# Attention values taken by mixing the normalised input rows first and applying the value weights afterwards, with own tokens in strides

## The diff under test

The values of all tokens are no longer projected. The normalised input rows are split into rounded parts, `x_hi` and `x_lo`, and the probabilities into `PT_hi` and `PT_lo`; `keys_mix` multiplies the rows with the probabilities, for eight blocks of 128 features, into `mix_diff` and `mix_fox`, and `value_diff` and `value_fox` apply the value weights to these mixed rows of the own tokens. A core's 64 tokens are now four runs of 16, one in each tile of 128 tokens, so that the part of key tile `i` skips the runs before it, by 16 columns a head and tile. The scores and both gates are interleaved in the order without value tiles. The loads are reordered: the constants come ahead of `own_t`, the own rows `x_own` after the weights of the second key group, the value weights later into other places of the arena, the search weights after `keys_mix` (two chunks) and after the value products (two), and the gathers' ring lies in other places. GpSimd no longer splits value weights.

```diff
-        xT = over("xT", "ring", KD * SEQ, [KD, SEQ])
-        w_hi = [over(f"w_hi{i}", "ring", (2 + i) * KD * W, [KD, W], F32R) for i in range(2)]
-        out_chunk = [over(f"out_chunk{i}", "ring", i * KD * W, [KD, W]) for i in range(2)]
...
+        order += [("forget", 0), ("headT", LAST_HEAD), ("lam", 0)]
+        order += [("score", 0), ("score", 1), ("gate", (0, 0)), ("gate", (0, 1)), ("score", 2), ("mix", 1), ("decay", 0), ("gate", (0, 2)),
+                  ("score", 3), ("gate", (0, 3)), ("score", 4), ("mix", 3), ("gate_read", 0), ("score", 5), ("mix", 4), ("PT", 0),
+                  ("gate", (1, 0)), ("score", 6), ("mix", 5), ("PT", 1), ("gate", (1, 1)), ("score", 7), ("mix", 6), ("PT", 2),
+                  ("gate", (1, 2)), ("mix", 7), ("PT", 3), ("gate", (1, 3)), ("gate_read", 1), ("PT", 4), ("PT", 5), ("PTm", 0)]
+        order += [("keys_mix", f) for f in range(KD)]
+        order += [("value_diff", 0), ("value_fox", 0), ("ydT", 0), ("value_fox", 1), ("yf", 0)]
+        order += [("branch", 0), ("branch", 1), ("merge", 0), ("out", 0), ("h2", 0)]
...
             sp.dma_start(wf[:, :, :], w_kp[:, :, FF:FF + N_FOX]).then_inc(own_in, 16)
-            for i in range(NT):
-                sp.dma_start(xin[i], x[i * P:(i + 1) * P, :]).then_inc(x_in[i], 16)
+            sp.dma_start(xin[META_R][0:STACK, :], meta).then_inc(x_in[META_R], 16)
+            load(chunk[1], landed["FK"], w_in, FK)
             for h in range(2):
                 sp.dma_start(xin[OWN_R][h * OWN:(h + 1) * OWN, :], x_own).then_inc(x_in[OWN_R], 16)
-            sp.dma_start(xin[META_R][0:N_META, :], meta).then_inc(x_in[META_R], 16)
...
+            load(w_q[0], landed["Q"], w_in, DQ)
+            load(w_q[1], landed["Q"], w_in, FQ)
             sp.wait_ge(s["kv_item"], ITEMS)
-            load(0, w_in, DVO)
+            load(w_gate[0][0], landed["GA"], w_in, GATES)
+            sp.wait_ge(s["kv_item"], ITEMS + NT)
+            load(w_value[0], landed["DV"], w_in, DVO)
+            sp.wait_ge(s["q_done"], 1)
+            load(w_gate[0][1], landed["GA"], w_in, GATES + W)
+            load(w_gate[1][0], landed["GB"], w_in, GATES + 2 * W)
             sp.wait_ge(s["kv_item"], 2 * ITEMS)
-            load(1, w_in, FV)
-            sp.wait_ge(s["q_done"], 1)
-            load(2, w_in, GATES)
-            load(3, w_in, GATES + W)
+            load(w_gate[1][1], landed["GB"], w_in, GATES + 3 * W)
+            sp.dma_start(bias, b_gate).then_inc(bias_in, 16)
+            sp.wait_ge(s["dec_ready"], 1)
+            load(w_value[1], landed["FV"], w_in, FV)
...
+            load(w_branch[0], [branch_in[0]] * 2, w_bd, 0, 4)
+            load(w_branch[1], [branch_in[1]] * 2, w_bf, 0, 4)
+            sp.wait_ge(s["gate_mm"], 2)
+            load(out_chunk[0], landed["O"], w_out, 0)
+            load(out_chunk[1], landed["O"], w_out, W)
+            sp.wait_ge(s["ph_fox"], KD)
+            load(pq_chunk[0], landed["PQ0"], w_pq, 0)
+            load(pq_chunk[1], landed["PQ0"], w_pq, W)
...
+            sp.wait_ge(s["yf_psum"], 1)
+            load(pq_chunk[2], landed["PQ1"], w_pq, 2 * W)
+            load(pq_chunk[3], landed["PQ1"], w_pq, 3 * W)
...
-            def PV(t):
-
-                if t == 0:
-                    pe.wait_ge(s["v_copied"], 2 * NT)
-                    pe.wait_ge(s["vm_copied"], 2)
...
+            def keys_mix(f):
+
+                fs = slice(f * P, (f + 1) * P)
+                kinds = ((bank((0, 3)[f % 2])[:, 0:DIFF_ROWS], DIFF_COLS, PT_lo_diff, "ph_diff", "mix_diff_ready"),
+                         (bank(4 + f % 2), FOX_COLS, PT_lo_fox, "ph_fox", "mix_fox_ready"))
+                for kind, (o, cols, low, signal, read) in enumerate(kinds):
+                    if f == 0:
+                        pe.wait_ge(s["PT_high"], (2, 6)[kind])
+                        pe.wait_ge(s["PT_low"], (2, 6)[kind])
+                        pe.wait_ge(s["PTm_low"], 1 + kind)
+                        pe.wait_ge(s["PTm_high"], 2 + 2 * kind)
+                        if kind == 0:
+                            pe.wait_ge(s["gate_read"], 2)
+                            pe.wait_ge(s["xn_ready"], NT)
+                            pe.wait_ge(s["xm_ready"], 1)
+                    if f >= 2:
+                        pe.wait_ge(s[read], f - 1)
+                    for i in range(NT):
+                        out_ = from_block(o, i)
+                        hi, lo = from_block(PT_hi[:, i, cols], i), from_block(low[:, i, :], i)
+                        mm(out_, x_hi[:, i, fs], hi, start=(i == 0), stop=False)
+                        mm(out_, x_hi[:, i, fs], lo, start=False, stop=False)
+                        mm(out_, x_lo[i][:, fs], hi, start=False, stop=False)
+                    mm(o, xm[0:STACK, fs], PTm[0:STACK, cols], start=False, stop=True).then_inc(s[signal], 1)
+
+            def value_diff(_):
+
+                pe.wait_ge(s["mix_diff_ready"], KD - 1)
+                for j in range(2):
+                    for f in range(KD):
+                        if j == 0 and f % 4 == 0:
+                            pe.wait_ge(landed["DV"][f // 4], 16)
+                        if j == 0 and f == KD - 1:
+                            pe.wait_ge(s["mix_diff_ready"], KD)
                         for h in range(2):
-                            d = slice(h * DH, (h + 1) * DH)
-                            if t < 2:
-                                head = 2 * t + a
-                                o, c0, q = PS[d, W + head * OWN:W + (head + 1) * OWN], head * DV + h * DH, a
...
+            def value_fox(part):
+
+                for j in (2 * part, 2 * part + 1):
+                    for f in range(KD):
+                        if j == 0 and f % 4 == 0:
+                            pe.wait_ge(landed["FV"][f // 4], 16)
+                        if j == 0 and f == 0:
+                            pe.wait_ge(s["mix_fox_ready"], KD)
+                        for h in range(2):
+                            head = 2 * j + h
+                            ins = mm(PS[h * OWN:(h + 1) * OWN, W + j * OWN:W + (j + 1) * OWN], w_value[1][:, f, head * DH:(head + 1) * DH],
+                                     mix_fox[:, f, head * OWN:(head + 1) * OWN], start=(f == 0), stop=(f == KD - 1))
+                if part:
+                    ins.then_inc(s["yf_psum"], 1)
...
+
+                if i == 0:
+                    act.wait_ge(s["kv_item"], ITEMS)
+                copy(x_hi[:, i, :], xin[i], "xn_high", rstd[:, 8 + i:9 + i])
 
...
-            def ysum(_):
-                act.wait_ge(s["pv_done"], 2)
-                nc.scalar.activation(ysq, PS[:, W:W + 4 * OWN], ACT.Square).then_inc(s["ysq_ready"], 1)
-                act.wait_ge(s["ysum_ready"], 1)
-                root(yr, PS[:, YSUM], DV, "y_std")
+                if t == 0:
+                    act.wait_ge(s["kv_item"], 2 * ITEMS)
...
+            def keys_mix(f):
+                act.wait_ge(s["ph_fox"], f + 1)
+                copy(mix_fox[:, f, :], bank(4 + f % 2), "mix_fox_ready", small[:, S_MIXG + f:S_MIXG + f + 1])
...
+            def xsplit_rows(i):
+                dve.wait_ge(s["xn_high"], i + 1)
+                stt(out=x_lo[i], in0=xin[i], scalar=rstd[:, 8 + i:9 + i], in1=x_hi[:, i, :].bitcast(F32), op0=ALU.mult,
+                    op1=ALU.subtract).then_inc(s["xn_ready"], 1)
...
                     pool.wait_ge(s["y_done"], j - RING + 1)
                 if j < SLOTS - 1:
@@ -1309,6 +1364,10 @@
...
+def own_rows(c):
+    return (np.arange(BLOCKS)[:, None] * P + c * BQ + np.arange(BQ)[None, :]).reshape(-1)
 
```

More of the change, by code:

```diff
@@ L40 @@
 DQ, DK, DVO, FQ, FK, FV = (i * W for i in range(6))
+BLOCKS = NT
+BQ = OWN // BLOCKS
+FOX_ROWS, DIFF_ROWS = N_FOX * OWN, 4 * OWN
+THIRD = 32
+STACK = 3 * THIRD
 FF = 6 * W
@@ L43 @@
 PH, NKEYS, TOPK = 8, 128, 16
-FOX_PARTS = 4
+GATE_PARTS = 4
 EARLY = 2
@@ L60 @@
 OWN_R, META_R = NT, NT + 1
-Q_HEAD = 2 * ITEMS
+HEAD_ITEMS = [(0, 0), (0, 1), (0, 2), (0, 3), (0, META_ITEM), (1, 0), (1, 1), (1, 2), (1, 3), (2, 0), (1, META_ITEM)]
+HEAD_OF = {item: n for n, item in enumerate(HEAD_ITEMS)}
+Q_HEAD = HEAD_OF[(2, 0)]
+LAST_HEAD = len(HEAD_ITEMS) - 1
 MLO = 32
@@ L90, in over @@
             return nc.alloc_sbuf_tensor_at(name, [P, *dims], dt, offset=base + 4 * (at[place] + skip))[:]
+        R0, R1, R2, R3 = (i * KD * W for i in range(4))
         kT = over("kT", "kT", 0, [2, 4, KEYS])
-        V = over("V", "V", 0, [NT, D])
-        Vm = over("Vm", "V", NT * D, [D])
         xin = [over(f"xin{i}", "V", i * D, [D]) for i in range(ITEMS)] + [over("xin_meta", "probs", 4 * KEYS, [D])]
-        h_hi = over("h_hi", "ring", 0, [KD, SEQ], F32R)
-        h_lo = over("h_lo", "ring", KD * SEQ, [KD, SEQ], F32R)
@@ L99, in build @@
-        xT = over("xT", "ring", KD * SEQ, [KD, SEQ])
-        w_hi = [over(f"w_hi{i}", "ring", (2 + i) * KD * W, [KD, W], F32R) for i in range(2)]
-        out_chunk = [over(f"out_chunk{i}", "ring", i * KD * W, [KD, W]) for i in range(2)]
```

(100 more changed lines are left out.)

390 lines of the change are left out of this document (177 added, 213 removed).

## The computation

```python
h = _rmsnorm(hstream, norm_mix_g[layer])          # 16 meta tokens + 512 tokens, 1024 wide
proj = h @ w_in                                   # dq dk dv | fq fk fv | f | gate a | gate b
o = _blocked_attention(dq, dk, dv, chunk_ids, chunk_ids)           # 2 maps x 4 heads, value width 128
od = _rmsnorm(o[:, 0] - lam * o[:, 1], diff_subln_g) * (1.0 - lam_init)
of = _blocked_attention(fq, fk, fv, frame_ids, frame_ids, log_decay=cum)   # 8 heads, width 64
...
# in _blocked_attention: key s is visible to query t iff k_ids[s] <= q_ids[t]
p = jax.nn.softmax(s, axis=-1).astype(v.dtype)
return jnp.einsum("bhqk,bhkv->bhqv", p, v)
...
merged = g_a * (y_a @ w_branch_diff) + g_b * (y_b @ w_branch_fox)
mix = merged @ w_out
hstream = hstream + mix
# then: h2 = rmsnorm(hstream); product-key search (8 heads, 128 x 128 keys, top 16),
# 128 experts a token gathered from peer_u and peer_v, gelu, weighted sum, added to hstream
```

## Where the time went without the edit

| what | value |
|---|---|
| time, median of 3 runs | 427.07 us (425.64 to 440.57) |
| the profiled execution's own time | 423.17 us |
| its span, slowest core | 421.4 us |
| spans of the eight cores | 410.8 to 421.4 us |
| mean granted TensorE clock of that core | 0.806 |
| TensorE busy | 312.4 us, 74% |
| VectorE busy | 232.3 us, 55% |
| ScalarE busy | 109.1 us, 26% |
| GpSimd busy | 115.2 us, 27% |
| moved by DMA | 114.01 MB, 271 GB/s on average |
| gathers (`ring<-uv,idx`) | 67.11 MB |

### One profiled run, no edit

The page is one execution under the profiler, slowest core; times in us unless marked ns, Lnnn a source line. Parts: engine busy times, 40 slices in busy tenths (PEclk is TensorE's granted clock), DMA queues, the critical chain, the costliest instruction groups (busy, mean ns, idle before and its releaser), DMA issues.

```text
span 421.4 us, 4037 instructions; the slowest of 8 cores (410.8 to 421.4 us)
## 1 busy us (share of the span) xinstructions
PE 312.4 (74%) x1388; PEld 159.5 (38%) x1388; DVE 232.3 (55%) x568; ACT 109.1 (26%) x230; POOL 115.2 (27%) x103
## 2 busy tenths in 40 slices
PE   7993599999999999986870755664375566666665
PEld 6782488758857886522540400110010000010100
DVE  3716975436573232321296188889886454555454
ACT  5655335334834222620110221210310000000000
POOL 1006512420343000000075034384466332332000
PEclk9997789999999999998696768697888555555556
DMA  7999960089106976999969999999999999999993
GB/s 214 259 279 334 307 210 1 0 229 297 75 0 173 320 255 159 299 348 292 350 218 308 322 341 338 345 342 334 346 341 332 314 350 340 335 346 336 345 367 123
DMA packets 32842, 114.01 MB, mean 271 GB/s; under 512 B 3621, under 2 KB 4645, under 8 KB 24629
## 3 DMA queue, kind: packets, MB, share of 16 engines
q0 software_dynamic: 9360, 67.11, 46.9%
q1 hardware_dynamic: 23461, 46.63, 36.2%
HBM read 113.48 MB, written 0.26 MB: 270 GB/s over the span
## 4 chain that ended last, share of the span: by engine, by line
PE 38%; DMA 29%; DVE 16%; SPq 5%; issue 4%; another core or an unknown queue 3%; ACT 3%; POOL 1%; DVEq 0%
DMA ring<-uv,idx 22%; PE PS L468 9%; DVE dot_junk L1228 7%; PE PS L417 5%; PE PS L419 5%; PE PS L418 5%; DMA pq_chunk<-w_pq 4%; DMA xin<-x_own 3%; PE PS L681 3%; SPq L340 2%; PE PS L519 2%; DVE sq L1007 1%; PE PS L414 1%; PE PS L415 1%
## 5 line engine op out<-in xcount | busy, mean ns | idle before, releaser
L681 PE MATMUL PS<-ring,diag 128*64 128x512 f32 x256 | 105.7, 930 | 70.8 <-DVE diag L1217 70.6
L1305 POOL DMA_INDIRECT ring<-uv,idx x63 | 73.6, 1168 | 173.4 <-PE PS L681 85.4
L1228 DVE CUSTOM_DVE_ANT_0 dot_junk<-ring,h2dup 128x1024 f32<-128x1024 f32 x64 | 78.3, 1223 | 36.4 <-DMA ring<-uv,idx 36.3
L681 PEld LDWEIGHTS PS<-ring,diag 128*64 128x64 f32 x256 | 17.1, 183 | 158.1 <-DVE diag L1217 153.9
L417 PE MATMUL PS<-w_hi,h_hi 128*128 128x512 f32 x128 | 52.0, 406 | 2.0 <-DVE chunk_lo L948 1.9
L896 ACT ACTIVATE act<-dots 128x1 f32<-128x1 f32 x64 | 13.0, 203 | 150.3 <-DVE dots L1228 150.3
L419 PE MATMUL PS<-chunk_lo,h_hi 128*128 128x512 f32 x128 | 50.6, 395 | 0.0
L418 PE MATMUL PS<-w_hi,h_lo 128*128 128x512 f32 x128 | 50.5, 395 | 0.0
L1264 POOL TENSOR_TENSOR chunk_lo<-chunk,w_hi 128x1024 fp32r<-128x1024 f32 x12 | 31.7, 2645 | 58.5 <-ACT w_hi L708 58.5
L1217 DVE TENSOR_SCALAR diag<-stack,act,gate 128x64 f32<-128x64 f32 x64 | 27.6, 432 | 16.4 <-ACT act L896 16.3
L417 PEld LDWEIGHTS PS<-w_hi,h_hi 128*128 128x128 f32 x128 | 24.4, 190 | 7.9 <-issue 2.1
(11 more groups left out here) (219 smaller groups left out, 351.3 us busy)
## 6 DMA issues: line engine op xcount, KB each, us to landing
chunk<-w_in SPq DMA_DIRECT2D x18, 1024.0 KB, 14.0
pq_chunk<-w_pq SPq DMA_DIRECT2D x8, 1024.0 KB, 17.2
out_chunk<-w_out SPq DMA_DIRECT2D x4, 1024.0 KB, 16.6
xT<-x_t SPq DMA_DIRECT2D x8, 256.0 KB, 7.1
chunk<-w_in SPq DMA_DIRECT2D x8, 256.0 KB, 6.4
xin<-x SPq DMA_DIRECT2D x4, 512.0 KB, 9.7
chunk<-w_bf SPq DMA_DIRECT2D x2, 1024.0 KB, 16.4
chunk<-w_bd SPq DMA_DIRECT2D x2, 1024.0 KB, 9.8
```

What stands on the lines that cost most here:

```text
L681: ins = mm(PS[h * OWN:(h + 1) * OWN, 5 * W:6 * W], diag[:, j % 4, :], ring[j % RING][:, D + h * W:D + (h + 1) * W], start=(j == 0), stop=( ...
L1228: nc.vector.tensor_tensor_reduce(out=dot_junk, in0=ring[j % RING][:, 0:D], in1=h2dup, scale=1.0, scalar=0.0, op0=ALU.mult, op1=ALU.add, ac ...
L1305: nc.gpsimd.indirect_dma_start(ring[j % RING], None, uv, bass.IndirectOffsetOnAxis(ap=idx[:, j:j + 1], axis=0)).then_inc(gathered[j % RING ...
```

## Forecast, written ahead of the run

The prediction took TensorE to bound the kernel ahead of the gathers and DMA behind 211 us. With scores and gates to 131 us, mix to 157 us and first gather at 198 us, it summed 13 to 14 us less: 413 us, range 402 to 427.

## Timing with the edit

The kernel now needs 0.85% more time.

| what | before | after |
|---|---|---|
| ratio of times | 1 | 1.0085, 95% interval 1.0057 to 1.0113 |
| lowest time of 25 | 422.96 us | 427.33 us |
| span of core 5 in the profile | 421.4 us | 424.7 us |
| first gather starts, core 5 | 211.3 us | 213.8 us |
| from the first gather to the end, core 5 | 210.1 us | 210.9 us |

In many executions, of either kernel and in the experiments too, two or more cores of a die ran at a lower clock than the others; the ratios leave those executions out, and every row and start time of a core in this document is of a core that was not among them. The kernel became slower by 0.85%, some 3.6 us, which lies within 2%; a gain of 3% had been forecast.

The account below looks back on a forecast made before the run.

Parts of the forecast that it names:

- a gain of 3%: Whole kernel: 13 to 14 us less, 413 us; chance 0.67 for faster by over 2%.
- The gathers' stage moves, but does not shorten: Behind 211 us: bound by DMA, 209.7 us at a share of 0.95; the change only moves this stage.
- The value projection, 49 us, goes: Ahead of the gathers: 224 matmuls removed, at 0.218 us each, are 49 us.
- Scores and gates last from about 86 to 131 us: Ahead of the mix: some 30 us of matmuls, no longer covering the decay chain or the softmax.
- its rival: Before the first gather: narrow matmuls cost as wide ones and idle stretches lower the clock; about 440 us, 0.09 for slower.
- The mix ends some 26 us after its start: Behind scores and gates: 208 matmuls, 52,224 columns, 22 us with width paid in proportion; ending near 157 us.
- Narrow matmuls might cost as much as wide ones: In the mix: 208 matmuls of 0.218 us are 45 us, mix ending near 185 us; 0.09 for slower.
- The first gather comes 41 us behind the mix: Between mix and gathers: the first gather starts at 198 us against 211 us, 41 us behind the mix.
- the 17.66 us wait for the search weights: Ahead of the gathers: goes, mostly replaced by the value, branch and output products standing in line there.
- Own rows loaded later win 5 us at the front: At the front: the first keys' rotation waited 12.83 us for own rows; loading these later wins about 5 us.
- the forecast 198 us: Start of the first gather: 198 us against 211 us, 41 us behind a mix ending near 157 us.

## Review

### Why the prediction was wrong

The main cause, first: the removed value matmuls were the work under which VectorE and ScalarE finished the last heads, the forget gates and the softmax. Without them this chain set the pace, and TensorE paid twice, by standing idle for 19.1 us and by running at half clock afterwards, some 9.6 us. From 86.7 us to the end of the products of probabilities and values (before) or of the mix (after), on core 5:

| | before | after |
|---|---|---|
| TensorE work, at full clock | 91.2 us | about 62.9 us (72.5 busy less 9.6) |
| lost by the low clock | 0 | about 9.6 us |
| idle | 0 | 19.1 us |
| sum | 91.2 us | 91.6 us |

28 us of matmul work were saved, and 29 us were lost again. The rest of core 5's loss lies behind it: from there to the first gather 33.4 us before and 35.5 us after, and 0.8 us in the gathers' stage, together 3.3 us from 421.4 to 424.7 us. Both ways of paying are shown by runs, the idle time in part. Filling the idle places of the changed kernel with dummy matmuls held the clock at 1.00 and moved the first gather 7 us forward, the ratio from 1.0085 to 0.9978. Leaving out the forget gates and their decay chain, without touching a matmul, started the mix and the first gather 11.3 us earlier on core 5, with a ratio of 0.9887. It took away the waits for the forget gates and the decay factors, 8.5 us, and brought one of 2.1 us for ScalarE; the other waits, for the last heads and the last probabilities, are read from the rows alone. And the old kernel with 28 us of its value matmuls left out started its gathers only 7.6 us earlier (medians of the cores), ratio 0.9826, with idle time and low clock in the same stretch, in part behind other work of ScalarE and GpSimd than in the changed kernel.

Point by point:

- **The gathers' stage moves, but does not shorten.** Right for core 5: 210.1 us before, 210.9 us after. Over the cores the median went from 209.6 to 211.4 us, for a reason that stays open.
- **The value projection, 49 us, goes.** Right as work, or a little more: the 0.218 us a matmul were the mean of 316 matmuls of several widths, and one of 512 columns takes 0.23 us, so 224 take 51 us. It went wrong when it was taken as time. The saved matmuls stood beside a chain on other engines.
- **Scores and gates last from about 86 to 131 us.** This is the step that failed. They lasted until 145.6 us. The prediction said that the decay chain and the softmax were no longer covered, so the mechanism was seen, but the whole phase was taken at 45 us, some 30 us of matmuls and 15 us for all else, and the low clock was a term that it put at nothing: the clock stood in its rival only. Measured from 86.7 us: 33.3 us of matmuls at full clock, 19.1 us idle, in waits of 3.9, 2.5, 3.9, 4.6 and 2.2 us for VectorE among others, and about 6.5 of the 9.6 us of low clock. Of the 14.6 us missed, the clock is thus 6.5 us, the idle time 4.1 us, the work 3.3 us and the later start 0.7 us.
- **The mix ends some 26 us after its start.** Too short: 32.7 us. At full clock it takes 29.5 us, as the run with the dummy matmuls shows, not the 22 us of its columns. At 0.23 us for 512 columns they are 23.5 us; the other 6 us are the floor, as most matmuls of 64 to 192 columns cost 0.11 us, nearly as much as one of 256. The 272-column matmul of 0.13 us, from which width seemed to be paid in proportion, was too wide to show it. The rest, 3.2 us, is the low clock at its start. Both together put its end at 178.3 us, where 157 us were forecast.
- **Narrow matmuls might cost as much as wide ones**, the way to the slow side. Wrong as told: 0.11 against 0.23 us, and the narrow ones are 64 to 192 columns wide, none 16. But the other half of that rival, that idle stretches lower the clock of what follows, came true. The time that it gave, 440 us, is too high by some 12 us.
- **The first gather comes 41 us behind the mix.** Too long: 35.5 us. So the tail was better than forecast by 5.5 us, and the value products (9.2 us) with the branch and output products did take the place of the 17.66 us wait for the search weights.
- **Own rows loaded later win 5 us at the front.** Nothing was won: the wait for the own rows of 12.83 us became one of 12.91 us for the meta rows, which stood behind the same queue of loads and ahead of the first rotation in ScalarE's order. The first transpose of keys started at 53.7 us instead of 52.5 us.

Sum of the misses on core 5: 14.6 us in the scores and gates, 6.7 us in the mix, 5.5 us back in the tail; 15.8 us, which is the distance of the forecast 198 us and the measured 213.8 us of the first gather.

The strided order of the tokens did win something, but less than its columns say: with the skip taken out, half as many columns again in the mix, the mix grew by 5.3 us on core 5, by 6.9 us at full clock, and not by 11.8 us.

That the slowest core became only 0.85% slower has a second side. In the profile of the kernel before, cores 0, 3, 4 and 6 started their gathers at 201.3 to 204.9 us and cores 1, 2, 5 and 7 at 208.7 to 211.3 us, though their value products ended within 3.5 us of each other. Two things set the late ones apart. The loads of the search weights, which stand in the chain of waits of every core but core 0, ended at 195.1 to 196.9 us on cores 3, 4 and 6 and at 199.1 to 200.4 us on the late four. And from there to the first gather it took 7.9 to 8.0 us at a granted clock of 1.00 on cores 3, 4 and 6, but 9.6 us at 0.82 on core 7 and 10.8 to 11.0 us at 0.67 to 0.69 on cores 1, 2 and 5. In the changed kernel all six cores whose rows are used start at 210.6 to 215.2 us, and core 5's clock is 1.00 from the mix to the first gather. The median core thus lost about 7 us and the slowest about 4 us: the kernel before had already paid, on its slowest cores, for a wait and the low clock behind it. Why the loads reached some cores later was not tried.

### What to carry to other kernels

Before you take matmuls away from a busy TensorE, write down what the other engines do under them, from the same window of the profile: the length that remains is that chain, and each idle stretch makes what follows slower as well. The worth of a matmul depends on its place: 28 us of them beside a chain gave 7.6 us, while a mix that was 17.4 us shorter, where nothing else waited, brought the first gather 16.9 us forward. When skipping masked columns makes matmuls narrow, price them with the floor of the smallest ones in the trace, not by their columns.

### What the runs showed of the hardware

- The floor of a matmul with 128 columns of weights of the rounded type, loaded anew for each: about 0.11 us at clock 1.00, and 0.21 us at clock 0.50, here at the start of the changed kernel's mix (the first line is of 256 columns, the others of 128):

```profile
150.80 0.21 PE PS L574
151.01 0.11 PE PS L572
151.12 0.21 PE PS L573
```

- Two VectorE operations took three eighths and a sixth of their time once GpSimd no longer worked beside them. Before, with two subtractions on GpSimd, 3.3 us each, from 112.3 to 118.9 us, and after, with none:

```profile
112.27 6.64 POOL L1264 TENSOR_TENSOR chunk_lo<-chunk,w_hi 128x1024 fp32r<-128x1024 f32 x2 [24.32 <-ACT w_hi L708]
```

```profile
L1043 DVE TENSOR_TENSOR_SCAN cum<-ones,z x1: 3335/3335/3335, 113.4 to 113.4; 8x528 f32<-8x528 f32 x1
```

```profile
L1081 DVE TENSOR_TENSOR_SCAN cum<-ones,zmin x1: 1246/1246/1246, 118.6 to 118.6; 8x528 f32<-8x528 f32 x1
```

The cast behind it went from 2.43 to 0.42 us. The scan ended at 116.7 us, which is the end of the first subtraction, 115.6 us, plus the 1.25 us that the scan takes alone; the cast ended at 119.2 us, the end of the second, 118.9 us, plus 0.3. The Trainium skill, "SBUF — State Buffer", section "Terms", says that VectorE and GpSimd share a pair of ports, that it is held for a whole instruction and that the loser blocks; these times agree. The operation just ahead of the scan does not: it took 0.63 us beside the first subtraction and 0.69 us in the changed kernel. No run moved the subtractions alone, so the cause is argued. In all, the scan and the cast became 4 us shorter, and the decay chain still came to the surface, since it had been covered before.
